# Seven slots for the rows of peer_u and five for those of peer_v, in place of six and six

## The chip, the cores and the metric

One core of one Trainium2 chip runs the kernel. The metric is the device time of one execution in microseconds (us); lower is better. TensorE (PE) multiplies, VectorE (DVE) and ScalarE (ACT) do element-wise work, GpSimd (POOL) issues the indirect transfers (gathers), and SyncE (SP) issues the other loads and stores. All transfers run on the core's 16 DMA engines.

## The reference, cut to what matters

The program is one inference step of a small decoder layer: a short convolution, an RWKV-7 time mix, a layer norm, and then a channel mixer named PEER, for 1024 prompt tokens (8 blocks of 128) and 8 sample tokens. PEER takes most of the time. Each token picks, for each of 8 heads, 16 of 16384 experts, and of each expert it needs one row of `peer_u` and one of `peer_v` (1024 numbers of 4 bytes each):

```
def block(args):
    xc, ic, gc = args
    hu = jnp.einsum('tkd,td->tk', peer_u[ic], xc)
    act = jax.nn.gelu(hu, approximate=False) * gc
    return jnp.einsum('tk,tkd->td', act, peer_v[ic])
```

So a block of 128 tokens needs 8 x 16 = 128 gathers of `peer_u` and as many of `peer_v`. One gather brings one row for each of 128 tokens, 128 x 4 KB = 512 KB.

## The kernel before, in words

The long part of the program is `steady_phase`. It goes in **turns**: a turn is one head of one block, 16 pairs of rows, and each of its 16 steps is called a **slot** here (`a_turn(turn, n, nb, ...)` on every engine, n being the head, `s` the slot). There are 8 blocks x 8 turns, then one short turn for the 8 rows of the sample tokens.

In a slot each engine does this:

- DVE waits for the landing of one u row and forms its dot product with the tokens (L1859 and L1860, an instruction that the profile calls CUSTOM_DVE). It counts the semaphore `dots`. The gates of a turn follow from its dots.
- PE takes the v row of the turn before, at the same slot: it waits for the landing (L1452) and for a diagonal matrix of gates that ACT made, and adds the product to the block's sum in two matmuls of 512 columns (L1458), which the profile shows as four. It counts `v_used`.
- In between all engines do a step of the **front** of the next block: first 58 slots of products of the time mix (L1320, DVE at L1667 and L1676, ACT at L1526), which hand results to and fro between PE, DVE and ACT in every slot; then some 20 slots of norms and of the output projection (`norm_slot`; PE at L1371 with two more such matmuls in a slot); then the queries and the choice of keys (L1389, L1398, L1765 to L1770). In the last block the front is the short one of the sample tokens, and from its sixth turn on there is none; there DVE picks the experts of the sample tokens (`sample_pick`).
- At the change of blocks ACT takes the finished sum out of PSUM (L1591) and DVE normalizes it in the slots of turn 1 (`finish`, L1928).

The rows lie in two rings inside one tensor, `rings`: u has 6 slots and v has 6 (`RING`, L59). POOL fills them in a fixed order, one list that it works off strictly one after the other (L1287 to L1295): in slot s it issues the u gather of the row RING ahead, after DVE has done the dot of slot s, and then the v gather of the row RING ahead in PE's order, after PE has used the v row of slot s:

```
                for s in range(TOPK if dots_left else TOPK + EACH - RING):
                    row = turn * TOPK + s
                    if row + RING < PAIRS_LEFT + EACH:
                        next_u(row)
                    if row - TOPK + RING >= 0:
                        next_v(row - TOPK)
```

`next_u(row)` waits for `dots` to be row + 1 and gathers row + RING (L1273); `next_v(row)` waits for `v_used` (which starts at RING) and gathers row + RING (L1285). The remaining 4 of the 16 slots of `rings`, with 8 more of another tensor, hold the weights of the queries (NW = 12).

## Time and profile before

| | |
|---|---|
| median of 3 runs | 3459.09 us (3457.07 to 3459.7) |
| the profiled execution's own time | 3459.07 us |
| its span in the profile | 3457.3 us |
| busy share of PE, DVE, POOL, ACT | 92%, 70%, 61%, 25% |
| moved by DMA | 1188.71 MB, of these 1099.09 MB by POOL's gathers |

The profile covers one execution. Its span runs from the first to the last instruction; 1.8 us of the execution's time lie outside. A stretch A to B is given in us from the span's start. Gathers start at 598 us; the blocks' turns fill the rest. POOL's busy time in a gather is the writing of its descriptors; the transfer comes after that, and its end is seen where an engine that waits for it starts.

### The profile page before, as it was taken

To read this page: it belongs to the slowest core of one execution; us is meant where nothing else is said; L and a number is where in the kernel's file an instruction comes from. 1 tells how busy PE (TensorE), PEld (TensorE's weight loads), DVE (VectorE), ACT (ScalarE), POOL (GpSimd) and SP (SyncE) were. 2 spreads that over 40 slices of the span, in tenths; PEclk is the share of its full clock that TensorE was granted. 3 is DMA by queue.
4 is the path that set the end of the run, shared out by engine and by line. 5 is a ranking of instruction groups with operands and counts; after the bars stand their busy time and mean duration, and the time that the engine had idled before them with its cause. 6 is when DMAs were issued, how large, how long until landed. Compare 5 with 4: busy or idle time off the path is not lost.

```text
span 3457.3 us, 52925 instructions
## 1 busy us (share of the span) xinstructions
PE 3190.7 (92%) x17635; PEld 1690.7 (49%) x17635; DVE 2406.8 (70%) x5829; ACT 858.8 (25%) x2040; POOL 2117.8 (61%) x2229
## 2 busy tenths in 40 slices
PE   4999998699999999999999999999999999989976
PEld 2665665454644454445444544454445444534522
DVE  5464324866876787678767876787678767877885
ACT  1332111122232222222322232223222222231221
POOL 0002810576677677766776677667766776776665
PEclk9999999899999999999999999999999999999999
DMA  4335232899999999999999999999999999999998
GB/s 158 105 110 146 84 113 92 296 394 359 384 393 407 399 409 402 401 396 408 404 402 392 408 404 402 391 408 405 400 392 408 406 398 389 408 409 370 409 373 317
DMA packets 381788, 1188.71 MB, mean 344 GB/s; under 512 B 49298, under 2 KB 96790, under 8 KB 381392
## 3 DMA queue, kind: packets, MB, share of 16 engines
q0 software_dynamic: 302112, 1099.09, 81.4%
q1 hardware_dynamic: 77680, 84.07, 7.4%
q8 instruction: 145, 2.38, 0.3%
q10 hardware_dynamic: 1728, 2.16, 0.2%
q14 instruction: 123, 1.01, 0.1%
HBM read 1161.67 MB, written 31.94 MB: 345 GB/s over the span
## 4 chain that ended last, share of the span: by engine, by line
PE 47%; DVE 15%; DMA 13%; issue 11%; POOL 4%; DVEq 0%; ACT 0%; POOLq 0%
PE ep_ps L1458 27%; DMA rings<-in_peer_v_dram,idx 10%; PE front_ps L1320 7%; PE ep_ps L322 5%; DVE rings L1860 5%; POOL rings L734 4%; PE front_ps L1371 4%; PE front_ps L1389 2%; DMA rings<-in_peer_u_dram,idx 2%; DVE top_places L1766 1%; DVE top_places L1769 1%; DVE others L1767 1%; DVE top_val L1768 1%; DVE top_idx L1770 1%; DVE top_val L1765 0%
## 5 line engine op out<-in xcount | busy, mean ns | idle before, releaser
L1458 PE MATMUL ep_ps<-rings,diag 128*128 128x512 f32 x4084 | 1986.7, 614 | 134.0 <-DMA rings<-in_peer_v_dram,idx 123.6
L734 POOL DMA_INDIRECT rings<-in_peer_u_dram,idx x1024 | 981.4, 958 | 623.8 <-issue 384.4
L1860 DVE CUSTOM_DVE_ANT_0 rings<-rings,x_ps 128x1024 f32<-128x1024 f32 x1024 | 1238.6, 1212 | 100.4 <-DMA rings<-in_peer_u_dram,idx 84.6
L734 POOL DMA_INDIRECT rings<-in_peer_v_dram,idx x1024 | 987.2, 964 | 372.7 <-issue 285.6
L1458 PEld LDWEIGHTS ep_ps<-rings,diag 128*128 128x128 f32 x4084 | 716.1, 192 | 906.0 <-issue 592.6
L1585 ACT ACTIVATE diag<-ident,act_v 128x128 f32<-128x128 f32 x1021 | 377.0, 394 | 510.7 <-PE ep_ps L1458 506.4
L1389 PEld LDWEIGHTS front_ps<-h1T,wq_ring 128*128 128x128 f32 x1728 | 215.0, 197 | 49.8 <-issue 49.8
L492 PE MATMUL job_ps<-rings,w_ring 128*128 128x352 f32 (+2 forms) x672 | 208.8, 474 | 7.9 <-DMA w_ring<-in_w_in_dram 4.0
L1389 PE MATMUL front_ps<-h1T,wq_ring 128*128 128x128 f32 (+1 forms) x1728 | 214.5, 277 | 1.2 <-issue 1.2
L1564 ACT ACTIVATE q_T<-front_ps 128x128 f32<-128x128 f32 (+1 forms) x144 | 38.3, 266 | 672.2 <-PE front_ps L1389 672.2
L322 PE MATMUL ep_ps<-rings 128*128 128x352 f32 x576 | 197.4, 478 | 0.0
L492 PEld LDWEIGHTS job_ps<-rings,w_ring 128*128 128x128 f32 (+2 forms) x672 | 127.6, 191 | 88.5 <-issue 14.0
L1676 DVE TENSOR_TENSOR r_<-front_ps,r_ 128x256 f32<-128x256 f32 x85 | 36.1, 425 | 156.3 <-PE front_ps L1320 155.9
L1526 ACT ACTIVATE u<-front_ps 128x256 f32<-128x256 f32 x102 | 39.1, 384 | 365.0 <-PE front_ps L1320 356.7
L322 PEld LDWEIGHTS ep_ps<-rings 128*128 128x128 f32 x576 | 103.2, 191 | 51.4 <-issue 6.4
L474 POOL DMA_DIRECT2D scratch_op_first<-alpha x4 | 2.2, 554 | 183.4 <-DVEq L632 183.4
L1570 ACT ACT_TABLE_LOAD x78 | 100.1, 1283 | 1.4
L1398 PEld LDWEIGHTS front_ps<-keysT,q_T 128*128 128x128 f32 (+1 forms) x288 | 50.1, 183 | 97.2 <-issue 97.2
L1526 ACT ACTIVATE n<-front_ps 128x256 f32<-128x256 f32 x85 | 32.6, 383 | 242.0 <-PE front_ps L1320 229.4
L1860 DVE DVE_READ_ACCUMULATOR2_ANT hu<- 128x1 f32 x1024 | 84.8, 83 | 0.0
L1676 DVE TENSOR_TENSOR q_<-front_ps,q_ 128x256 f32<-128x256 f32 x51 | 21.7, 425 | 88.8 <-PE front_ps L1320 83.5
L1398 PE MATMUL front_ps<-keysT,q_T 128*128 128x128 f32 (+1 forms) x288 | 58.3, 285 | 26.9 <-DVE others L1767 20.1
(357 smaller groups left out, 3107.8 us busy)
## 6 DMA issues: line engine op xcount, KB each, us to landing
wq_ring<-scratch_wq_tiles SPq DMA_DIRECT2D x44, 512.0 KB, 6.9
rings<-in_peer_u_dram,idx POOLq DMA_INDIRECT x1024
rings<-in_peer_v_dram,idx POOLq DMA_INDIRECT x1024
ops<-scratch_op_blocks SPq DMA_DIRECT2D x35, 256.0 KB, 8.4
scratch_wq_tiles<-in_w_q_dram SPq DMA_DIRECT2D x16, 512.0 KB, 5.5
w_ring<-in_w_in_dram SPq DMA_DIRECT2D x12, 512.0 KB, 4.1
rings<-in_w_in_dram SPq DMA_DIRECT2D x12, 512.0 KB, 6.6
xrow<-in_x_prompt_dram SPq DMA_DIRECT2D x8, 512.0 KB, 3.7
```

Of the source, the lines that this page charges most:

```text
L322: mm = pe.matmul(t.out_ps[:, unit % 2, 0:COLS3], t.conv.w[:, w % N_CONV_W, kt, :], t.hT[:, kt, third * COLS3:(third + 1) * COLS3], start=k ...
L492: last = pe.matmul(jobs_ps[i % 2][0:m, a, 0:COLS3], w_ring[:, n % NW, k, 0:m], t.hT[:, k, a * COLS3:(a + 1) * COLS3], start=(k == 0), stop ...
L734: return pool.indirect_dma_start(out=ring, out_offset=None, in_=table, in_offset=bass.IndirectOffsetOnAxis(ap=index, axis=0))
L1320: last = pe.matmul(ps(name)[rows, c, :], a[rows, c, :], b[rows, :] if b is eye else b[rows, c, :], start=(n == 0), stop=(n == len(pairs) - 1))
L1371: last = pe.matmul(wide_ps[0:rows, half, :], y_in[:, 0:rows], w_o[:, kt, half * 512:(half + 1) * 512], start=(kt == 0), stop=(kt == KT - 1))
L1389: last = pe.matmul(bank[2 + j % 2][:, 0:rows], w_q(wq_slot[nb, j])[:, kt, :], h1T[:, kt, 0:rows], start=(kt == 0), stop=(kt == KT - 1))
L1398: pe.matmul(score_ps(j)[0:rows, 0:N_KEYS], q[:, j % 2, 0:rows], t.keysT[:, half_head(nb, j), :], start=True, stop=True).then_inc(front_pe. ...
L1458: mm = pe.matmul(out_ps[:, half, :], diag[:, number % DIAGS, :], v[:, row % RING, half * 512:(half + 1) * 512], start=head == 0 and s == 0 ...
L1526: act.activation(copied[name][:, :, :], ps(name), ACT.Copy).then_inc(copies.at(reader[name][1]), 1)
L1570: act.activation(act_v[:, par, cols], hu[:, par, cols], ACT.Gelu).then_inc(gelu_ready, 1)
L1585: act.activation(diag[:, number % DIAGS, :], t.ident[:, :], ACT.Copy, scale=gate).then_inc(diag_ready, 1)
L1860: dve.tensor_tensor_reduce(u[:, row % RING, :], u[:, row % RING, :], x, 1.0, 0.0, ALU.mult, ALU.add, hu[:, par, s:s + 1]).then_inc(dots, 1)
```

## The change

`RING` is split in two: u has seven slots, v has five. Every place that named RING names the ring it means. The sum, 12, and with it NW and the memory, stay the same.

```diff
-RING = 6
+U_RING, V_RING = 7, 5
...
-        u, v = t.rings[:, 0:RING, :], t.rings[:, RING:2 * RING, :]
+        u, v = t.rings[:, 0:U_RING, :], t.rings[:, U_RING:U_RING + V_RING, :]
...
-            for s in range(RING):
+            for s in range(U_RING):
                 gather(pool, u[:, s, :], d["peer_u"][0], idx[:, 0, s:s + 1]).then_inc(u_landed[s], 16)
...
             def next_u(row):
-                after = row + RING
+                after = row + U_RING
...
             def next_v(row):
-                after = row + RING
+                after = row + V_RING
...
-                    pool.wait_ge(v_used, RING + sums_before(row) + 1)
+                    pool.wait_ge(v_used, V_RING + sums_before(row) + 1)
...
-                for s in range(TOPK if dots_left else TOPK + EACH - RING):
+                for s in range(TOPK if dots_left else TOPK + EACH - V_RING):
                     row = turn * TOPK + s
-                    if row + RING < PAIRS_LEFT + EACH:
+                    if row + U_RING < PAIRS_LEFT + EACH:
                         next_u(row)
-                    if row - TOPK + RING >= 0:
+                    if row - TOPK + V_RING >= 0:
                         next_v(row - TOPK)
```

The lists of PE, DVE, ACT and SP have the same instructions in the same order as before; only the slot of the ring that they name differs. POOL's list differs at its two ends. This is the piece of the difference at the start of the gathers (L734 is the helper `gather`; - is before, + is now):

```order
 L1249 COPY samp_o<-samp_o 64x64
-L734 DMA rings<-in_peer_u_dram,idx 128x1024 x17
-L734 DMA rings<-in_peer_v_dram,idx 128x1024
-L734 DMA rings<-in_peer_u_dram,idx 128x1024
-L734 DMA rings<-in_peer_v_dram,idx 128x1024
-L734 DMA rings<-in_peer_u_dram,idx 128x1024
+L734 DMA rings<-in_peer_u_dram,idx 128x1024 x19
 L734 DMA rings<-in_peer_v_dram,idx 128x1024
 L734 DMA rings<-in_peer_u_dram,idx 128x1024
```

Before, 17 u gathers stand ahead of the first v gather; now 19 do. From there on u and v alternate as before, so every v gather in the middle of the list stands behind two more u gathers than it did.

This is the other end of POOL's list, where the u rows (and those of the sample tokens, `samp_idx`) run out:

```order
 L734 DMA rings<-in_peer_v_dram,idx 128x1024
 L734 DMA rings<-in_peer_u_dram,samp_idx 128x1024
-L734 DMA rings<-in_peer_v_dram,idx 128x1024 x9
+L734 DMA rings<-in_peer_v_dram,idx 128x1024 x11
 L734 DMA rings<-in_peer_v_dram,samp_idx 128x1024 x8
```

After the last u gather 19 v gathers are left in place of 17.

## Rows read from the trace of the kernel before

**Rows 1.** The page's first part, busy us by engine, and GB/s in 40 slices.
```profile
PE 3190.7 (92%) x17635; PEld 1690.7 (49%) x17635; DVE 2406.8 (70%) x5829; ACT 858.8 (25%) x2040; POOL 2117.8 (61%) x2229
...
GB/s 158 105 110 146 84 113 92 296 394 359 384 393 407 399 409 402 401 396 408 404 402 392 408 404 402 391 408 405 400 392 408 406 398 389 408 409 370 409 373 317
```

**Rows 2.** The page's chain that ended last, shares of the span by line.
```profile
PE ep_ps L1458 27%; DMA rings<-in_peer_v_dram,idx 10%; PE front_ps L1320 7%; PE ep_ps L322 5%; DVE rings L1860 5%; POOL rings L734 4%; PE front_ps L1371 4%; PE front_ps L1389 2%; DMA rings<-in_peer_u_dram,idx 2%; DVE top_places L1766 1%; DVE top_places L1769 1%; DVE others L1767 1%; DVE top_val L1768 1%; DVE top_idx L1770 1%; DVE top_val L1765 0%
```

**Rows 3.** Who waited for whom: us in total, times, longest us.
```profile
PEld ep_ps L1458 <- DMA rings<-in_peer_v_dram,idx: 280.6, 238, 3.0
...
POOL rings L734 <- DVE hu L1860: 196.4, 230, 7.8
...
POOL rings L734 <- PE ep_ps L1458: 131.0, 214, 4.7
...
PE ep_ps L1458 <- DMA rings<-in_peer_v_dram,idx: 123.6, 183, 2.5
...
DVE rings L1860 <- DMA rings<-in_peer_u_dram,idx: 84.6, 95, 2.3
```

**Rows 4.** A quiet stretch: us, busy of five engines, clock, DMA share, GB/s.
```profile
1390.00:1490.00 100.00, 99.54 (x778) 49.47 (x777) 67.60 (x151) 28.52 (x72) 71.69 (x76) 1.00 1.03 409
```

**Rows 5.** Timeline of POOL in the quiet stretch: start, us, instruction, idle before.
```profile
1395.55 0.94 POOL L734 DMA_INDIRECT rings<-in_peer_u_dram,idx  x1 [0.30 <-issue]
1396.81 0.95 POOL L734 DMA_INDIRECT rings<-in_peer_v_dram,idx  x1 [0.31 <-issue]
```

**Rows 6.** Timeline of PE's weight loads there, the first of each v row.
```profile
1406.18 0.30 PEld L1458 LDWEIGHTS ep_ps<-rings,diag 128*128 128x128 f32 x2 [0.25 <-DMA rings<-in_peer_v_dram,idx]
...
1408.74 0.30 PEld L1458 LDWEIGHTS ep_ps<-rings,diag 128*128 128x128 f32 x2
```

**Rows 7.** Timeline of POOL, the second v gather of the program.
```profile
638.31 0.94 POOL L734 DMA_INDIRECT rings<-in_peer_v_dram,idx  x1 [0.30 <-issue]
```

**Rows 8.** Timeline of PE, the second v row of the program.
```profile
643.74 1.98 PE L1458 MATMUL ep_ps<-rings,diag 128*128 128x512 f32 x4 [0.39 <-DMA rings<-in_peer_v_dram,idx]
```

**Rows 9.** Stretches of the norm slots, as rows 4: first, deepest and last.
```profile
1150.00:1170.00 20.00, 20.00 (x48) 8.80 (x47) 13.40 (x29) 5.87 (x12) 14.31 (x15) 1.00 1.00 380
...
2880.00:2930.00 50.00, 45.65 (x121) 22.08 (x120) 38.55 (x84) 13.28 (x28) 34.65 (x36) 0.93 0.99 374
3110.00:3120.00 10.00, 10.00 (x23) 3.02 (x23) 8.89 (x14) 1.67 (x4) 4.50 (x5) 1.00 0.89 333
```

**Rows 10.** Timeline of PE in the norm slots of one block.
```profile
1495.08 1.88 PE L1458 MATMUL ep_ps<-rings,diag 128*128 128x512 f32 x4
1496.79 1.88 PE L1371 MATMUL front_ps<-w_o,yc_block 128*128 128x512 f32 x4
1498.51 3.60 PE L1458 MATMUL ep_ps<-rings,diag 128*128 128x512 f32 x8
```

**Rows 11.** Timeline of POOL in the same slots.
```profile
1495.31 1.45 POOL L734 DMA_INDIRECT rings<-in_peer_u_dram,idx  x1 [1.13 <-DVE hu L1860]
...
1502.04 0.94 POOL L734 DMA_INDIRECT rings<-in_peer_u_dram,idx  x1 [1.13 <-DVE hu L1860]
```

**Rows 12.** Stretches at the start of a block (turn 1): first and last.
```profile
1370.00:1390.00 20.00, 20.00 (x162) 9.88 (x161) 15.95 (x36) 8.33 (x20) 15.47 (x15) 1.00 0.95 343
...
2760.00:2780.00 20.00, 20.00 (x168) 9.90 (x165) 14.80 (x33) 7.02 (x17) 15.43 (x16) 1.00 0.97 358
```

**Rows 13.** Stretches in the first block, and in the last with no front.
```profile
810.00:860.00 50.00, 49.01 (x207) 23.62 (x208) 36.10 (x70) 14.61 (x29) 29.45 (x31) 1.00 0.92 330
920.00:970.00 50.00, 46.56 (x199) 27.66 (x197) 41.10 (x133) 10.98 (x31) 31.73 (x34) 1.00 0.94 343
3310.00:3340.00 30.00, 20.85 (x42) 7.33 (x43) 26.66 (x72) 7.47 (x17) 17.65 (x19) 0.99 0.86 310
3370.00:3390.00 20.00, 13.55 (x30) 5.09 (x29) 16.40 (x42) 4.36 (x11) 12.68 (x14) 1.00 0.97 361
```

**Rows 14.** Timeline of DVE in the last block, the dot ahead of a pick.
```profile
3301.08 1.22 DVE L1860 CUSTOM_DVE_ANT_0 rings<-rings,x_ps 128x1024 f32<-128x1024 f32 x1 [1.24 <-DMA rings<-in_peer_u_dram,idx]
```

**Rows 15.** Timeline of POOL there.
```profile
3316.65 0.94 POOL L734 DMA_INDIRECT rings<-in_peer_v_dram,idx  x1 [0.30 <-issue]
3322.32 0.94 POOL L734 DMA_INDIRECT rings<-in_peer_u_dram,idx  x1 [4.73 <-PE ep_ps L1458]
```

**Rows 16.** Timeline of PE near the end, a v row.
```profile
3417.04 1.98 PE L1458 MATMUL ep_ps<-rings,diag 128*128 128x512 f32 x4 [0.58 <-DMA rings<-in_peer_v_dram,idx]
```

More of the change, by code:

```diff
@@ L869, in steady_phase @@
         x = flat(x_ps[:, :, :])
-        u_landed = [sem(f"u_landed{s}") for s in range(RING)]
-        v_landed = [sem(f"v_landed{s}") for s in range(RING)]
+        u_landed = [sem(f"u_landed{s}") for s in range(U_RING)]
+        v_landed = [sem(f"v_landed{s}") for s in range(V_RING)]
         wq_loaded = [sem(f"wq_loaded{s}") for s in range(NW)]
@@ L1270, in next_u @@
                 pool.sem_inc(waited_pool, 1)
-                gather(pool, u[:, after % RING, :], d["peer_u"][0], index_of(after)).then_inc(u_landed[after % RING], 16)
+                gather(pool, u[:, after % U_RING, :], d["peer_u"][0], index_of(after)).then_inc(u_landed[after % U_RING], 16)
             def next_v(row):
-                after = row + RING
+                after = row + V_RING
                 if after == 0:
@@ L1451, in a_turn @@
                         row = (turn - 1) * TOPK + s
-                        pe.wait_ge(v_landed[row % RING], (row // RING + 1) * 16)
+                        pe.wait_ge(v_landed[row % V_RING], (row // V_RING + 1) * 16)
                         number = sums_before(row)
@@ L1457, in a_turn @@
                                 pe.wait_ge(sum_read, 2 * old_block + 1 + half)
-                            mm = pe.matmul(out_ps[:, half, :], diag[:, number % DIAGS, :], v[:, row % RING, half * 512:(half + 1) * 512],
+                            mm = pe.matmul(out_ps[:, half, :], diag[:, number % DIAGS, :], v[:, row % V_RING, half * 512:(half + 1) * 512],
                                            start=head == 0 and s == 0, stop=head == H - 1 and s == TOPK - 1)
@@ L1483, in a_turn @@
                         number = sums_before(row)
-                        pe.wait_ge(v_landed[row % RING], (row // RING + 1) * 16)
+                        pe.wait_ge(v_landed[row % V_RING], (row // V_RING + 1) * 16)
                         pe.wait_ge(diag_ready, number + 1)
                         for half in range(2):
-                            mm = pe.matmul(wide_ps[0:NS, half, :], diag[:, number % DIAGS, 0:NS], v[:, row % RING, half * 512:(half + 1) * 512],
+                            mm = pe.matmul(wide_ps[0:NS, half, :], diag[:, number % DIAGS, 0:NS], v[:, row % V_RING, half * 512:(half + 1) * 512],
                                            start=e == 0, stop=e == EACH - 1)
@@ L1582, in diagonal @@
                     number = sums_before((turn - 1) * TOPK + s)
-                    act.wait_ge(v_used, number + 1 + RING - DIAGS)
+                    act.wait_ge(v_used, number + 1 + V_RING - DIAGS)
                     gate = act_v[:, 1 - par, s:s + 1] if s < TOPK else act_v[:, par, s - TOPK:s - TOPK + 1]
@@ L1816, in pick_slot @@
                     if i == PICK_STEPS - 1:
-                        dve.wait_ge(v_used, turn * TOPK - TOPK + RING)
+                        dve.wait_ge(v_used, turn * TOPK - TOPK + V_RING)
                         dve.sem_inc(waited_dve, 1)
@@ L1843, in a_turn @@
                         row = PAIRS_LEFT + e
-                        dve.wait_ge(u_landed[row % RING], (row // RING + 1) * 16)
-                        dve.tensor_tensor_reduce(u[:, row % RING, :], u[:, row % RING, :], x_samp, 1.0, 0.0, ALU.mult, ALU.add,
+                        dve.wait_ge(u_landed[row % U_RING], (row // U_RING + 1) * 16)
+                        dve.tensor_tensor_reduce(u[:, row % U_RING, :], u[:, row % U_RING, :], x_samp, 1.0, 0.0, ALU.mult, ALU.add,
                                                  samp_hu[:, e:e + 1]).then_inc(dots, 1)
@@ L1858, in a_turn @@
                     row = turn * TOPK + s
-                    dve.wait_ge(u_landed[row % RING], (row // RING + 1) * 16)
-                    dve.tensor_tensor_reduce(u[:, row % RING, :], u[:, row % RING, :], x, 1.0, 0.0, ALU.mult, ALU.add,
+                    dve.wait_ge(u_landed[row % U_RING], (row // U_RING + 1) * 16)
+                    dve.tensor_tensor_reduce(u[:, row % U_RING, :], u[:, row % U_RING, :], x, 1.0, 0.0, ALU.mult, ALU.add,
                                              hu[:, par, s:s + 1]).then_inc(dots, 1)
@@ L1884, in a_turn @@
                     if sums:
-                        dve.wait_ge(v_used, turn * TOPK - TOPK + RING)
+                        dve.wait_ge(v_used, turn * TOPK - TOPK + V_RING)
                         dve.sem_inc(waited_dve, 1)
@@ L1909, in take_v @@
                 i = on_dve.index(row)
-                dve.wait_ge(v_landed[row % RING], (row // RING + 1) * 16)
+                dve.wait_ge(v_landed[row % V_RING], (row // V_RING + 1) * 16)
                 acc, gate, first = ((samp_acc, samp_hu[:, row - PAIRS_LEFT:row - PAIRS_LEFT + 1], i == len(LAST_ON_DVE)) if row >= PAIRS_LEFT
@@ L1913, in take_v @@
                 if first:
-                    ins = dve.tensor_scalar(acc, v[:, row % RING, :], gate, None, ALU.mult)
+                    ins = dve.tensor_scalar(acc, v[:, row % V_RING, :], gate, None, ALU.mult)
                 else:
                     dve.wait_ge(v_taken, i)
-                    ins = dve.scalar_tensor_tensor(out=acc, in0=v[:, row % RING, :], scalar=gate, in1=acc, op0=ALU.mult, op1=ALU.add)
+                    ins = dve.scalar_tensor_tensor(out=acc, in0=v[:, row % V_RING, :], scalar=gate, in1=acc, op0=ALU.mult, op1=ALU.add)
                 ins.then_inc(v_taken, 1)
```

16 lines of the change are left out of this document (8 added, 8 removed).

## The prediction

> **What bounds the kernel now.** I read the page's first two parts first [rows 1]. PE is busy for 92% of the span, but the GB/s of the 40 slices stand near 400 from the ninth on, the part with the gathers: what is moved, not what is computed, looks like the limit. A quiet stretch of 100 us shows the full rate, 409 GB/s at a DMA share of 1.03 [rows 4]. One slot needs a u and a v gather, 2 x 512 KB, and 1.049 MB at 409 GB/s take 2.56 us. PE's weight loads for two v rows in a row start 2.56 us apart, the first after a wait for the landing [rows 6]: in quiet stretches the kernel moves exactly as fast as DMA delivers.
>
> The second question is which of the two rings the engines miss. The chain that ended last holds transfers of peer_v with 10% and of peer_u with 2% [rows 2]. The waits say the same: PE's weight loads waited 280.6 us for v in 238 places and PE itself 123.6 us (partly the same time), DVE 84.6 us for u in 95 places [rows 3]. POOL in turn was held 196.4 us by DVE's dots and 131.0 us by PE [rows 3]. So it is v that arrives in the last moment, u seldom.
>
> The third is how much lies in the queue. Counting both lists from the first row, the v gather that POOL starts at 1396.81 [rows 5] brings the row that PE loads at 1408.74 [rows 6]: 11.9 us. With almost nothing ahead of it, the second v gather of the program starts at 638.31 [rows 7] and PE starts on its row at 643.74 [rows 8]: 5.4 us. The difference, 6.5 us, is a queue of some five gathers. It is the cushion that DMA lives on when POOL is held.
>
> **Where the cushion runs out.** Stretches below 409 GB/s, stretch x (1 - rate / 409) of DMA time unused:
> - Norm slots, where PE has two more wide matmuls per slot and is busy without a gap [rows 9]: 1.4 us unused in the first such stretch, 4.3 in the deepest, 1.9 in the last; there are seven, one in each block from the second on. In them four PE records of a v row and four of the projection follow each other, 1.71 us each group [rows 10], so a slot takes up to 3.4 us, and POOL is held by DVE's dots [rows 11].
> - Starts of blocks (turn 1), where DVE also normalizes the old block [rows 12]: 3.2 us in the first, 2.5 in the last of five.
> - The first block, where the front runs faster than later: 9.7 and 8.1 us [rows 13].
> - The last block without a front, where DVE picks for the sample tokens in lumps: 7.3 and 2.4 us [rows 13].
>
> **The change, part by part.** No instruction comes or goes, no byte more is moved, and all lists but POOL's stay the same. POOL's list shifts: a v gather stands two u gathers further back. The condition under which POOL enters a slot (the slot's dot and the slot's v row done) is the same, and so is the number of gathers then issued, 12 ahead. What changes is whose rows they are: measured by what DMA has delivered, a u row comes 2 gathers earlier and a v row 2 gathers later, 2 x 1.28 = 2.56 us either way.
>
> *Quiet stretches: 0.* PE needs v at once, so PE, and with it the front that couples PE and DVE, runs 2.56 us further behind DMA. A ring of five must hold a v gather's way and its 2.0 us on PE [rows 16] within 5 x 2.56 = 12.8 us, so the way shrinks from 11.9 to at most 10.8 us. That is still twice the 5.4 us of an empty queue: DMA hides it. The Trainium skill ("Perfetto Trace Analysis", section What "DMA-bound" means) would go further: for a kernel bound on the DMA engines it names large descriptors as what matters, not the number of buffers. The quiet stretch agrees; whether the rest does is the first rival.
>
> *A. Norm slots: +9.1 us.* PE enters them one slot later against DMA, so the cushion is 2.56 us smaller, and DMA is dry sooner. Where the queue was already empty throughout, the stretch costs the full 2.56 us more; where it was never empty, nothing. The rates of 333 to 380 [rows 9] are those of a queue at its edge, so I take half, 1.3 us, seven times. Bounds: 0 and 17.9 us. The Trainium skill ("DMA: Bandwidth & Descriptors", section Anatomy of one DMA) gives 2.0 us plus bytes over 436 GB/s for a transfer, 3.2 us here, about 4.1 with POOL's 0.94; the trace shows 5.4 us [rows 7, 8], and the measurement decides. By the page each stretch would run dry 1.3 us later, A and B would all but vanish, and the sum would be near +1 us.
>
> *B. Starts of blocks: +3.2 us.* The same price, but POOL is hardly held there and other transfers (the old block's store, the next input) share the stretch, so I take a quarter, 0.65 us, five times. Bounds: 0 and 12.8 us.
>
> *C. First block: +2.6 us.* It is dry for most of 810 to 970 [rows 13], and PE enters it from waiting on v: one full price. Lower bound 0.
>
> *D. Last block without a front: -3 us.* Here DVE and PE are not coupled. DVE enters a pick from waiting for u (1.24 us at 3301.08 [rows 14]), then holds POOL: the u gather at 3322.32 comes 5.7 us after the one before it [rows 15]. The row names PE for this wait, but a u gather waits for dots alone. With u 2.56 us earlier DVE gets through earlier; the unused 7.3 and 2.4 us [rows 13] can give back 2.56 each, 5.1 us, at most. I take 3, since DVE's idle time before the picks is about 1 us a piece.
>
> *E. The end: +1.2 us.* The last u gather lands 2.56 us sooner, but 19 instead of 17 v gathers are left, and PE needs about 1.9 us per row [rows 16]: 3.8 - 2.56. Bounds -2.6 and +3.8.
>
> *Start: 0.* POOL can issue one u gather more before the first dot, but then waits for dots as before, and the first v gather comes one slot later; PE's rows of that turn lie beside DVE's longer work.
>
> Sum: 9.1 + 3.2 + 2.6 - 3 + 1.2 = +13.1 us on the profiled execution's own 3459.07 us (span 3457.3), which is within 0.02 us of the median of the runs: **3472 us**.
>
> **Rivals.**
> 1. *No change* (26%). Bytes and issue conditions are the same, and if the dips come from uneven engines rather than an empty queue, A and B are 0, and C, D and E cancel to about 1: 3460 us. For it: the DMA share stays at 0.95 or more in all but one of these dips [rows 9, 12]. Against: the rate falls with it.
> 2. *Full price* (16%). Every stretch of A and B is dry to the bottom: 17.9 + 12.8 + 2.6 - 3 + 1.2 = +31.5, 3491 us. For it: one slot is two fifths of the cushion. Against: the rates there are still 80% of full.
> 3. *Faster: DVE leads* (13%). POOL is held more by dots than by PE [rows 3], in the norm slots too [rows 11]. If DVE reached those places from waiting for u, a longer u ring would give there what A and B take: -9.1 - 3.2 - 5.1 + 1.2 = -16.2, 3443 us. It decides for this if DVE's dots come to wait for u more often than PE's loads wait for v; now it is 95 places against 238 [rows 3].
> That the change does not do what it says is excluded by POOL's list, which has moved as stated.
>
> **How the numbers follow.** The forecast has 45%. 0.2% is 6.9 us, about what a measurement of this kernel can tell from no change. Slower by more than that takes nearly all of the forecast and rival 2: 60%. The same: rival 1 and the forecast's lower edge, 27%. Faster: rival 3, 13%. The bounds of the terms add up to -7.7 (3451) and +37.1 (3496); to leave out no more than 2 in 10 the range runs from 3453 to 3494 us, which gives up most of rival 3 and the far end of rival 2.
>
> **What would show it.** PE's and its loads' waits for v should grow, DVE's waits for u should shrink well below 84.6 us, and v's way in quiet stretches should be under 11 us. GB/s in the seven norm stretches should fall below those of [rows 9], in 3310 to 3340 rise above 310, and quiet stretches stay at 409. If the rates in the norm slots are unchanged, A was wrong; if POOL is held by PE less than before, the whole reading is.

## The result and the profile after

The changed kernel takes 3482.64 us (median of 4 runs, 3480.54 to 3486.32) against 3458.08 us (3456.39 to 3459.70) for the kernel before on the same chip: ratio 1.0072, 95% interval 1.006 to 1.0085. It is 24.6 us slower. The forecast was +13.1 us, inside a range that reached to 3494. The profiled execution took 3483.3 us, its span is 3481.6, so 24.3 us more span than before.

The page of the kernel after: its busy times, its GB/s in 40 slices, and the chain that ended last.
```profile
PE 3194.8 (92%) x17635; PEld 1684.1 (48%) x17635; DVE 2398.6 (69%) x5829; ACT 859.3 (25%) x2040; POOL 2117.7 (61%) x2229
...
GB/s 157 109 113 152 74 107 112 301 385 364 376 391 405 391 409 388 404 393 407 392 408 387 408 393 402 390 408 388 402 388 409 395 399 379 409 408 362 406 385 304
...
PE ep_ps L1458 29%; DMA rings<-in_peer_v_dram,idx 16%; PE front_ps L1320 8%; PE ep_ps L322 5%; POOL rings L734 5%; PE front_ps L1371 3%; DVE rings L1860 3%; PE front_ps L1389 2%; DVE top_places L1766 0%; DVE top_places L1769 0%; DVE others L1767 0%; PE front_ps L1398 0%; DVE top_val L1768 0%; DVE ep_sums L714 0%; DVE ep_sums L715 0%
```
Against [rows 1] the busy times have hardly moved: no work was added. Against [rows 2] the chain's share of peer_v rises from 10% to 16%, and peer_u is gone from its list.

Who waited for whom in the kernel after (us in total, times, longest us); the last row is from the same view of DVE alone.
```profile
PEld ep_ps L1458 <- DMA rings<-in_peer_v_dram,idx: 344.3, 274, 4.3
...
POOL rings L734 <- PE ep_ps L1458: 190.7, 279, 4.7
POOL rings L734 <- DVE hu L1860: 186.4, 229, 7.8
...
PE ep_ps L1458 <- DMA rings<-in_peer_v_dram,idx: 162.6, 222, 3.8
...
DVE rings L1860 <- DMA rings<-in_peer_u_dram,idx: 19.5, 21, 1.4
```
The rows that answer to [rows 3]: the loads' waits for v went from 280.6 to 344.3 us, PE's from 123.6 to 162.6, POOL's for PE from 131.0 to 190.7, and DVE's for u fell from 84.6 to 19.5.

**Where the 24 us lie.** One line cuts the program into three parts in every trace: L1591, where ACT reads a finished block's sum out of PSUM. It runs first after block 0 and last after block 6. Its group in the view of one source line (duration min/median/max in ns, first and last start in us), before:
```profile
L1591 ACT ACTIVATE h1T<-ep_ps x14: 587/594/599, 1012.6 to 3089.3; 128x512 f32<-128x512 f32 x14
```
and after:
```profile
L1591 ACT ACTIVATE h1T<-ep_ps x14: 588/594/599, 1015.3 to 3113.3; 128x512 f32<-128x512 f32 x14
```
First part 1012.6 against 1015.3: +2.7 us. Middle, six blocks, 3089.3 - 1012.6 = 2076.7 against 2098.0: +21.3 us. Last part, span minus last start, 368.0 against 368.3: +0.3 us. The experiments below are read with the same three numbers.

**The middle, cut by stages.** I cut both traces at the landings of the same v rows, took the rate of each stretch, and counted the unused DMA time as the prediction did: stretch x (1 - rate / 409). That is rate not delivered, not engines standing idle: DMA's busy share, the column before the last, falls only from 1.03 at 409 GB/s to 0.98 at 367. For one of the six blocks, before: two stretches of the change to this block (from the middle of the last turn to the end of turn 0), two of turn 1 and the half turn behind it, and four from turn 4 to the middle of turn 6, in which the norm slots' lateness comes out. Columns as in [rows 4].
```profile
1295.00:1337.00 42.00, 36.75 (x188) 15.26 (x187) 31.12 (x75) 11.53 (x28) 30.95 (x33) 1.00 1.03 409
1337.00:1359.00 22.00, 21.01 (x186) 10.35 (x184) 13.74 (x31) 5.78 (x16) 15.92 (x17) 1.00 1.02 407
1359.00:1379.00 20.00, 19.31 (x148) 9.20 (x144) 15.31 (x34) 7.86 (x18) 13.86 (x15) 1.00 1.01 391
1379.00:1424.00 45.00, 44.89 (x404) 22.81 (x401) 31.13 (x73) 11.59 (x32) 33.07 (x35) 1.00 1.00 389
1466.00:1486.00 20.00, 20.00 (x125) 10.54 (x126) 14.07 (x31) 7.27 (x15) 13.01 (x14) 1.00 1.02 408
1486.00:1507.00 21.00, 21.00 (x50) 9.34 (x49) 19.50 (x38) 5.68 (x12) 14.40 (x15) 1.00 0.99 380
1507.00:1532.00 25.00, 20.92 (x52) 9.65 (x51) 16.70 (x31) 6.54 (x15) 17.66 (x18) 0.96 1.02 393
1532.00:1557.00 25.00, 24.65 (x110) 15.44 (x109) 19.57 (x59) 7.51 (x18) 18.66 (x21) 0.97 1.03 406
```
The same rows after:
```profile
1303.00:1344.00 41.00, 36.00 (x187) 14.93 (x187) 27.44 (x69) 10.57 (x28) 27.91 (x30) 1.00 0.99 382
1344.00:1366.00 22.00, 20.82 (x178) 10.11 (x176) 13.68 (x31) 5.72 (x15) 16.57 (x18) 1.00 1.02 403
1366.00:1386.00 20.00, 19.31 (x148) 9.18 (x144) 15.13 (x34) 7.77 (x18) 13.80 (x15) 1.00 1.01 401
1386.00:1433.00 47.00, 45.77 (x406) 23.23 (x406) 31.14 (x73) 12.04 (x35) 33.75 (x35) 1.00 1.01 394
1473.00:1495.00 22.00, 22.00 (x145) 11.56 (x145) 16.13 (x36) 8.22 (x16) 16.00 (x18) 1.00 1.00 391
1495.00:1517.00 22.00, 22.00 (x53) 9.80 (x52) 20.50 (x41) 5.41 (x13) 15.37 (x16) 1.00 0.98 367
1517.00:1543.00 26.00, 20.80 (x52) 8.59 (x51) 17.45 (x35) 8.73 (x17) 18.15 (x19) 1.00 1.03 399
1543.00:1566.00 23.00, 20.59 (x88) 12.40 (x89) 16.30 (x51) 4.65 (x13) 15.25 (x17) 1.00 1.03 409
```
In this block the change of blocks loses 0.1 and then 3.0 us, turn 1 3.1 and then 2.1, the norm slots 2.7 and then 3.9. From block to block the first two trade places; summed over the six blocks in the same way, with five of the experiments below beside them:

| unused DMA time, us | change of blocks | turn 1 | norm slots | other turns | sum |
|---|---|---|---|---|---|
| before | 0.5 | 13.4 | 20.1 | 1.4 | 35.4 |
| after | 8.6 | 18.3 | 27.2 | 2.5 | 56.6 |
| e3 | 0.4 | 8.7 | 28.6 | 2.1 | 39.7 |
| e4 | 7.1 | 17.5 | 28.6 | 1.8 | 55.0 |
| e6 | 4.4 | 18.8 | 29.5 | 5.2 | 57.9 |
| e7 | 6.8 | 6.5 | 33.8 | 4.6 | 51.7 |
| e9 | 2.8 | 7.0 | 24.0 | 2.7 | 36.5 |

The sum grows by 21.2 us where the middle grew by 21.3. It has to, since both kernels move the same bytes there; what the count adds is the place: 8.1 us where the kernel before lost next to nothing, the change of blocks, 4.9 in turn 1, 7.0 in the norm slots and 1.1 elsewhere.

**What happens at the change of blocks.** DVE and PE there, before: two rows of DVE's timeline, and PE's v row in the first slot of the new block.
```profile
1315.91 1.22 DVE L1860 CUSTOM_DVE_ANT_0 rings<-rings,x_ps 128x1024 f32<-128x1024 f32 x1
...
1319.67 0.43 DVE L1667 TENSOR_TENSOR ud<-front_ps,upper_in 128x256 f32<-128x256 f32 x1 [2.54 <-PE front_ps L1320]
```
```profile
1316.96 1.98 PE L1458 MATMUL ep_ps<-rings,diag 128*128 128x512 f32 x4 [0.57 <-DMA rings<-in_peer_v_dram,idx]
```
and after (DVE, PE, and POOL's list behind it):
```profile
1317.80 1.22 DVE L1860 CUSTOM_DVE_ANT_0 rings<-rings,x_ps 128x1024 f32<-128x1024 f32 x1
...
1326.69 0.43 DVE L1667 TENSOR_TENSOR ud<-front_ps,upper_in 128x256 f32<-128x256 f32 x1 [7.66 <-PE front_ps L1320]
```
```profile
1323.97 1.98 PE L1458 MATMUL ep_ps<-rings,diag 128*128 128x512 f32 x4 [0.58 <-DMA rings<-in_peer_v_dram,idx]
```
```profile
1326.76 0.94 POOL L734 DMA_INDIRECT rings<-in_peer_v_dram,idx  x1 [0.36 <-issue]
1329.85 1.01 POOL L734 DMA_INDIRECT rings<-in_peer_u_dram,idx  x1 [2.15 <-DVE hu L1860]
```
In the last turn of a block nothing couples DVE to PE: no row of DVE waits for PE there. Before, DVE's dot of the new block's first slot starts 1.1 us ahead of PE's v row of that slot (1315.91, 1316.96); after, 6.2 us ahead (1317.80, 1323.97): PE comes later and DVE, with its longer ring, may run further. Then the new block's first front slot makes DVE wait for PE, 7.66 us now and 2.54 before. While DVE stands, no dot is done, POOL stands at the next u gather (2.15 us), and the v gathers that PE will want stand behind it. DMA, which had moved 409 to 412 GB/s from 1305 to 1325, falls to 315 and 312 from 1335 to 1345, just where the tight part of the block begins. Whether the wait itself is the price, e3 and e4 below tell.

### The profile page after: what moved, and what is told of

Read it like the earlier page. It is cut to its first block, busy times and chain, and to the rows that moved or that the text cites. A ratio compares the mean times of both kernels' runs of the same rounds, so it can differ in the third digit from the quotient of the medians.

```text
span 3481.6 us, 52925 instructions
## 1 busy us (share of the span) xinstructions
PE 3194.8 (92%) x17635; PEld 1684.1 (48%) x17635; DVE 2398.6 (69%) x5829; ACT 859.3 (25%) x2040; POOL 2117.7 (61%) x2229
## 4 chain that ended last, share of the span: by engine, by line
PE 49%; DMA 16%; DVE 10%; issue 10%; POOL 5%; DVEq 0%; ACT 0%; POOLq 0%
PE ep_ps L1458 29%; DMA rings<-in_peer_v_dram,idx 16%; PE front_ps L1320 8%; PE ep_ps L322 5%; POOL rings L734 5%; PE front_ps L1371 3%; DVE rings L1860 3%; PE front_ps L1389 2%; DVE top_places L1766 0%; DVE top_places L1769 0%; DVE others L1767 0%; PE front_ps L1398 0%; DVE top_val L1768 0%; DVE ep_sums L714 0%; DVE ep_sums L715 0%
## 5 line engine op out<-in xcount | busy, mean ns | idle before, releaser
L1458 PE MATMUL ep_ps<-rings,diag 128*128 128x512 f32 x4084 | 1990.6, 613 | 175.2 <-DMA rings<-in_peer_v_dram,idx 162.6
L734 POOL DMA_INDIRECT rings<-in_peer_u_dram,idx x1024 | 983.1, 960 | 636.2 <-issue 392.2
L1860 DVE CUSTOM_DVE_ANT_0 rings<-rings,x_ps 128x1024 f32<-128x1024 f32 x1024 | 1235.9, 1210 | 36.7 <-DMA rings<-in_peer_u_dram,idx 19.5
L734 POOL DMA_INDIRECT rings<-in_peer_v_dram,idx x1024 | 987.3, 964 | 385.0 <-issue 255.3
```

Of the source, the lines that this page charges most:

```text
L734: return pool.indirect_dma_start(out=ring, out_offset=None, in_=table, in_offset=bass.IndirectOffsetOnAxis(ap=index, axis=0))
L1458: mm = pe.matmul(out_ps[:, half, :], diag[:, number % DIAGS, :], v[:, row % V_RING, half * 512:(half + 1) * 512], start=head == 0 and s == ...
L1860: dve.tensor_tensor_reduce(u[:, row % U_RING, :], u[:, row % U_RING, :], x, 1.0, 0.0, ALU.mult, ALU.add, hu[:, par, s:s + 1]).then_inc(dot ...
```

## The experiments

The last three columns are the three parts above, in us: for the kernel before itself, for the others the difference from it. A profiled execution can stand a few us off its kernel's median, so the parts show where, and the ratio shows how much.

| kernel | median (before) us | ratio, 95% interval | first part | middle | last part |
|---|---|---|---|---|---|
| before | | | 1012.6 | 2076.7 | 368.0 |
| change: u 7, v 5 | 3482.64 (3458.08) | 1.0072, 1.006 to 1.0085 | +2.7 | +21.3 | +0.3 |
| e1: u 5, v 7 | 3467.25 (3458.46) | 1.0028, 1.0019 to 1.0038 | +2.2 | +1.9 | +3.6 |
| e2: 6, 6, v first | 3458.01 (3458.46) | 1.0001, 0.9992 to 1.0011 | -3.3 | +1.0 | +1.2 |
| e3: 7, 5, v first | 3463.31 (3458.46) | 1.0014, 1.0004 to 1.0023 | +0.7 | +5.0 | -0.8 |
| e4: 6, 5 | 3489.19 (3458.46) | 1.0087, 1.007 to 1.0103 | +7.6 | +19.4 | +5.0 |
| e5: 5, 6 | 3465.17 (3458.31) | 1.0021, 1.0011 to 1.003 | +0.1 | +1.1 | +5.1 |
| e6: 7, 5, v first in turns 3 and 4 | 3488.61 (3458.31) | 1.0086, 1.007 to 1.0103 | +5.3 | +21.5 | +3.5 |
| e7: 7, 5, v first in turns 0 to 2 | 3476.28 (3458.31) | 1.0051, 1.0034 to 1.0067 | +2.8 | +15.2 | +0.1 |
| e8: 7, 4 | 3586.25 (3458.31) | 1.0369, 1.0352 to 1.0386 | +21.1 | +91.3 | +18.7 |
| e9: 7, 5, v first in turns 0 to 4 | 3463.31 (3459.21) | 1.0012, 1.0003 to 1.0022 | +0.6 | +2.0 | +0.7 |
| e10: 7, 4, v first | 3511.05 (3459.21) | 1.0154, 1.0137 to 1.0171 | +5.0 | +37.0 | +9.6 |
| e11: 6, 6, u grows at the end | 3463.55 (3459.21) | 1.0016, 1.0007 to 1.0026 | -1.1 | -0.3 | +5.1 |
| e12: as e11, not for the sample | 3456.82 (3458.23) | 0.9997, 0.9988 to 1.0006 | +0.2 | -0.1 | -3.8 |

**The mirror.** The change with the numbers exchanged:
```diff
-U_RING, V_RING = 7, 5
+U_RING, V_RING = 5, 7
```


> The mirror of the change: five slots for u, seven for v. Theory (cushion): what counts is where a gather stands among DMA's deliveries relative to the engine that wants it. PE wants v in the last moment, DVE had some 2 us to spare on u (median, before the change). With five and seven a v gather comes one gather (2 x 1.28 us) earlier and a u gather as much later, so u becomes the late one: between +3 and +10 us against the kernel before (3461 to 3468), PE's waits for v well under the 163 us of the changed kernel, DVE's waits for u well over its 20 us. Rival S (only v's number of slots counts): the effect turns round, about -20 us (3438). Rival U (any unequal split costs): about +24 us (3482).

+8.8 us, in the theory's range at its upper end: neither does an unequal split as such cost 24 us, nor do more v slots gain. DVE now waits for u 345.5 us in 372 places, PE less for v:
```profile
DVE rings L1860 <- DMA rings<-in_peer_u_dram,idx: 345.5, 372, 2.9
...
PEld ep_ps L1458 <- DMA rings<-in_peer_v_dram,idx: 234.2, 182, 4.9
...
PE ep_ps L1458 <- DMA rings<-in_peer_v_dram,idx: 101.9, 144, 4.1
```
But the middle costs only 1.9 us. The two rings are not alike: v is dear in the coupled blocks, u in the last part (+3.6). The +2.2 of the first part is not found again with the same five u slots in e5 (+0.1).

**Only POOL's order, with six and six.**
```diff
-                    if row + U_RING < PAIRS_LEFT + EACH:
-                        next_u(row)
                     if row - TOPK + V_RING >= 0:
                         next_v(row - TOPK)
+                    if row + U_RING < PAIRS_LEFT + EACH:
+                        next_u(row)
```


> Six and six as before, but POOL issues a slot's v gather before its u gather. Theory (cushion): each v row comes one gather (1.28 us) earlier among DMA's deliveries and each u row 1.28 us later, which is within what DVE has to spare: about -8 us against the kernel before (-3 to -12, so 3446 to 3455). Rival S (only v's number of slots counts): 0 (3458). Rival U (any unequal split costs): 0. Rival O (POOL is now held by PE's v row ahead of its u gather, and DVE starves): +10 us or more, with DVE's waits for u over 150 us.

No change at all: the theory's -8 us fell. The waits show how little their sums say: u's rose from 84.6 to 291.5 us, v's fell from 280.6 to 255.2 [rows 3], and the time stayed.
```profile
DVE rings L1860 <- DMA rings<-in_peer_u_dram,idx: 291.5, 344, 2.7
...
PEld ep_ps L1458 <- DMA rings<-in_peer_v_dram,idx: 255.2, 214, 3.6
```
With six slots v had cushion enough: 1.28 us more of it buys nothing. The cost is a bend, not a line.

**The change with the v gather first.** The same edit of the order on the changed kernel.

> Seven and five as in the change, but a slot's v gather stands before its u gather. POOL's list then has the gathers in the same order as that of the kernel before; what differs is which slot's dot and which slot's v row each waits for. Theory (cushion): v stands one gather later relative to its slot than before instead of two, so about half of the change: +12 us (+7 to +16, so 3465 to 3474). Rival O (only the order of the gathers in POOL's list counts): 0 (3458). Rival S (only v's number of slots counts): +24 us (3482).

+4.9 us, between the theory's half and the rival's nothing. One thing in the expectation is wrong: the list is not that of the kernel before. 18 u gathers stand ahead of the first v gather, between 17 before and 19 in the change, so the v gathers have moved half as far as in the change. With the same seven and five slots, the order in a slot alone decides some four fifths of the cost. That can be counted: between the release of a v slot and the use of the row that goes into it, DMA has time for two gathers per slot of the v ring, less the u gather that stands ahead if u goes first. Call it the room: 2 x 6 - 1 = 11 gathers before, 9 in the change, 10 here. One gather less of it costs 5 us, two cost 24.

**The seventh u slot taken away.**
```diff
-U_RING, V_RING = 7, 5
+U_RING, V_RING = 6, 5
...
-        NW = HELD_Q + ROOM - U_RING - V_RING
+        NW = HELD_Q + ROOM - 12
...
-        more_q = t.rings[:, U_RING + V_RING:ROOM, :].rearrange("p s (k c) -> p s k c", k=KT)
+        more_q = t.rings[:, 12:ROOM, :].rearrange("p s (k c) -> p s k c", k=KT)
```


> Six slots for u, five for v, the twelfth left idle: the seventh u slot of the change is taken away and nothing else. Theory (cushion): PE paces, and where its v rows stand is as in the change, so about as slow as the changed kernel, +24 us against the kernel before, and up to 3 us more, since the 3 us that the longer u ring gave back in the last block go (3482 to 3487). Rival X (it is the u gathers ahead of the v gathers, the seventh u slot itself, that cost): with six u slots the v gather stands one gather earlier in POOL's list, half of the change, +12 us (3470).

+30.7 us, 6 more than the change and 2 beyond the theory's end; rival X's +12 is out. The room is 9, as in the change. And its list of gathers is the very one of e3, with 18 u gathers ahead of the first v gather: the middle costs 19.4 us here and 5.0 there. It is not the order of the list that counts, but what each entry waits for: in e3 a v gather follows right on PE's release, and the u gather that goes with it comes behind. The middle is as slow as in the change (+19.4 and +21.3), so DVE's longer lead at the change of blocks costs 2 us at most. Nor is it PE's lateness against DMA by itself: with the same list PE comes as late in e3 as here. DVE's first front slot of the block shown above, in e3 and in e4:
```profile
1320.52 0.42 DVE L1667 TENSOR_TENSOR ud<-front_ps,upper_in 128x256 f32<-128x256 f32 x1 [5.09 <-PE front_ps L1320]
```
```profile
1330.33 0.42 DVE L1667 TENSOR_TENSOR ud<-front_ps,upper_in 128x256 f32<-128x256 f32 x1 [5.08 <-PE front_ps L1320]
```
DVE waits equally long, and POOL then stands at a u gather for 2.08 and 2.14 us; yet the change of blocks loses 0.4 us over the six blocks in e3 and 7.1 in e4. So the wait is met without loss where v has room for ten gathers, and not where it has nine. The seventh u slot bought 5 us in the first part and 5 us in the last:
```profile
L1591 ACT ACTIVATE h1T<-ep_ps x14: 589/594/599, 1020.2 to 3116.3; 128x512 f32<-128x512 f32 x14
```

**The counterpart.** As e4, with `U_RING, V_RING = 5, 6`.

> Five slots for u, six for v, the twelfth idle: the counterpart of the six and five just measured (+30.7 us), with the same 11 slots in all. The runs so far add up as two costs: one by where v stands in the coupled turns (nothing while a v gather stands no further back than in the kernel before), and one by u in the first block and in the last block without a front (+6 us with five slots). Theory: only the second is paid, +8 us against the kernel before (+5 to +12, so 3463 to 3470). Rival T (the total of slots counts, whoever has them): like six and five, +31 us (3489).

+6.9 us, as the theory said, nearly all of it (+5.1) in the last part; the first block, which the theory named as well, costs nothing (+0.1). Eleven slots cost 7 or 31 us, depending on who lacks the twelfth.

**Which places? Two hybrids, and a third.** On the changed kernel:
```diff
+                    v_first = n in (3, 4)
+                    if v_first and row - TOPK + V_RING >= 0:
+                        next_v(row - TOPK)
                     if row + U_RING < PAIRS_LEFT + EACH:
                         next_u(row)
-                    if row - TOPK + V_RING >= 0:
+                    if not v_first and row - TOPK + V_RING >= 0:
                         next_v(row - TOPK)
```


> Seven and five as in the change, but in the two turns of each block that hold the norm slots (the fourth and the fifth) POOL issues a slot's v gather before its u gather; the other turns as in the change. Term A alone is undone in the main. Theory (A is where most of the time goes): of the 24 us some 13 come back, +11 us against the kernel before (+7 to +15, so 3465 to 3473). Rival B (the starts of blocks are the dear places): +20 us or more (3478).

The other has `n in (0, 1, 2) and turn >= H` as its condition.

> The other way round: seven and five, v gather first only in the first three turns of each block from the second block on. Term B alone is undone in the main. Theory (A holds 16 of the 24 us, B 7): some 5 us come back, +19 us against the kernel before (+15 to +22, so 3473 to 3480). Rival B (the starts of blocks are the dear places): +12 us or less (3470).

The first missed, badly: +30.3 us, as rival B had it; nothing came back, and the norm slots themselves rose from 27.2 to 29.5 us unused. The second came in as expected, +18.0, where rival B had +12 or less. Their sum says that neither place holds the cost by itself: the two hybrids cover turns 0 to 4 between them and give back nothing and 6 us in the middle, while v first in all turns gave back 16 (e3). The count by stages above shows e7's trade: turn 1 falls from 18.3 to 6.5 us unused, and the norm slots rise from 27.2 to 33.8. So I changed the theory: a cushion has to be there before the time mix, because PE cannot build one in it (argued, not shown). The test is one condition, `n < 5`.

> Seven and five, v gather before u gather from the first to the fifth turn of each block (up to the end of the norm slots), u first in the last three. With v first in the fourth and fifth turn alone nothing came back (+30 us). Theory now (the cushion can only be built where PE is faster than DMA: in the last turns of a block; in the turns of the time mix PE is busy for 88 to 90 of 90 us, so what it does not have when it enters them it does not have in the norm slots either): with v first ahead of the time mix the norm slots get their cushion, +8 us against the kernel before (+3 to +13, so 3461 to 3471), near the +5 us of v first throughout. Rival (v first does its good in the last three turns, or in any turn by itself): +18 us or more (3476).

+4.1 us: turns 0 to 4 together give back 19 of the middle's 21 us, and in the count by stages the change of blocks, turn 1 and the norm slots all gain. But the norm slots gain least, 3 us against 11 in turn 1 and 6 at the change of blocks, and in e3, with v first throughout, they lose 28.6 us, more than in the change. So the runs show that v first has to hold over turns 0 to 4 together; that it does so by a cushion for the norm slots is not shown, and e3 speaks against it. What speaks for the theory are the quiet stretches: PE is busy there for 99.54 of 100 us before [rows 4], and for 89.21 of 90 after, at nearly the full rate of DMA; the profile shows no spare time in which it could get ahead. The quiet stretch of the kernel after:
```profile
1400.00:1490.00 90.00, 89.21 (x724) 44.66 (x725) 59.02 (x136) 23.71 (x63) 63.61 (x67) 1.00 1.02 406
```
By this reading, what e6 gives PE in turn 3 comes too late, and what e7 built it takes away just ahead of the norm slots.

**Four v slots.** As e4, with `U_RING, V_RING = 7, 4`.

> Seven slots for u, four for v, one idle: one more slot is taken from v. By shifts of the last v row of each block, a v gather that stands one gather further back than in the kernel before cost about 6 us in the coupled turns, two further back 22 us, so the second gather cost 16, about the full price of 12 stretches x 1.28 us = 15.4. Theory: below that every stretch is dry to the bottom and each further gather costs those 15.4 us; four v slots are two gathers further back than five: +24 + 31 = +55 us against the kernel before (+45 to +65, so 3503 to 3523). Rival L (a v row's way, 5.4 us with an empty queue, no longer fits between a release and its use: the quiet stretches slow down as well): over +100 us, and under 400 GB/s in the quiet stretches.

+127.9 us: rival L, the extrapolated full price is out. The quiet stretch of e8:
```profile
1400.00:1490.00 90.00, 83.26 (x690) 40.79 (x689) 57.43 (x132) 23.04 (x59) 60.18 (x62) 1.00 0.98 369
```
Here there is no cushion left at all. A v gather that POOL starts at 1461.26 is wanted and met at 1467.47, 6.2 us, near the 5.4 us of an empty queue [rows 7, 8]. POOL and PE's weight loads in e8:
```profile
1461.26 0.95 POOL L734 DMA_INDIRECT rings<-in_peer_v_dram,idx  x1 [0.30 <-issue]
```
```profile
1467.47 0.30 PEld L1458 LDWEIGHTS ep_ps<-rings,diag 128*128 128x128 f32 x2 [0.17 <-DMA rings<-in_peer_v_dram,idx]
```
At 369 GB/s a slot takes 2.84 us, so a v slot of the ring goes round once in 11.4 us on average, and PE is busy for only 83.26 of 90 us. Does this round set the pace, and is the u gather ahead part of it?

> Seven slots for u, four for v, one idle, as in the run with +128 us, but a slot's v gather before its u gather. In that run the quiet stretch fell to 369 GB/s: 1.049 MB in 2.84 us, so four slots make a round of 11.4 us from one use of a v slot to the next. Theory (round trip: use on PE, release, POOL, one u gather ahead, transfer, landing, use; DMA keeps its rate as long as the ring's slots x 2.56 us hold it): v first takes the u gather (1.28 us) out of the trip, 10.1 us for four slots x 2.56 = 10.2 us: the quiet stretches are back above 400 GB/s, and the time is +50 us against the kernel before (+35 to +80, so 3493 to 3538). Rival (the transfer alone makes the trip, whatever stands before it): quiet stretches stay near 369 GB/s and the time above 3570.

+51.8 us and 402 GB/s: it does, and it is. The quiet stretch of e10:
```profile
1400.00:1490.00 90.00, 88.57 (x760) 44.16 (x759) 57.18 (x134) 23.46 (x63) 62.76 (x68) 1.00 1.02 402
```
With that the middle of all kernels with one order throughout falls on one curve of the room, whatever the number of u slots:

| room, gathers | 7 | 8 | 9 | 10 | 11 | 12 | 13 |
|---|---|---|---|---|---|---|---|
| kernel | e8 | e10 | change, e4 | e3 | before, e5 | e2 | e1 |
| middle, us | +91.3 | +37.0 | +21.3, +19.4 | +5.0 | 0, +1.1 | +1.0 | +1.9 |

From 11 on it is flat; the change went from the last flat point two steps into the bend.

**An attempt at a faster one.** Six and six, but from row 978 on the u ring also takes the four slots in which the weights of the queries have been used up. Core of the edit:
```diff
+        MORE_U, GROW = 4, 978
+        WIDE = U_RING + MORE_U
...
+        def u_place(row):
+            return row % U_RING if row < GROW else (row - GROW) % WIDE
...
+                lead = U_RING if row < GROW else U_RING + min(MORE_U, (row - GROW) // 2 + 1)
+                while issued_u[0] <= min(row + lead, PAIRS_LEFT + EACH - 1):
```


> Six and six as before up to the third slot of turn 61 (the sixth turn of the last block); from there the u ring grows by the four slots that the weights of the queries have left by then, one more in every second slot. An attempt at a version that beats both: in the last block without a front, five u slots cost some 6 us, seven gave back 3 to 5. Theory (DMA runs dry there because POOL is held behind DVE's picks, and u gathers issued ahead fill it): -6 us against the kernel before (-3 to -10, so 3448 to 3455). Rival (POOL's pace of a gather, about that of DMA, leaves no time to run ahead): 0.

+4.3 us, and neither theory named why. The dip of [rows 13] is filled, 310 to 391 GB/s, but a new one opens after it. Stretches of e11, and POOL's row in it:
```profile
3310.00:3340.00 30.00, 22.24 (x45) 7.75 (x46) 26.63 (x72) 7.74 (x18) 20.57 (x21) 1.00 1.01 391
...
3380.00:3420.00 40.00, 27.32 (x51) 9.86 (x50) 17.76 (x33) 4.92 (x13) 23.91 (x22) 0.87 0.83 304
```
```profile
3387.53 0.94 POOL L734 DMA_INDIRECT rings<-in_peer_u_dram,samp_idx  x1 [7.81 <-DVE hu L1879]
```
The u gathers of the sample tokens now stand further ahead in the list than their expert numbers are ready, and the v gathers stand behind them for 7.8 us. (The row names DVE, but the dot that this gather waits for was done at 3377.5; SP starts the loads of the expert numbers and gates at 3380.98 and 3381.36.) So they were left in their old place:
```diff
-                while issued_u[0] <= min(row + lead, PAIRS_LEFT + EACH - 1):
+                while issued_u[0] <= (row + U_RING if issued_u[0] >= PAIRS_LEFT else row + lead) and issued_u[0] < PAIRS_LEFT + EACH:
```


> As the run before (six and six, the u ring grows by four slots from the third slot of turn 61), but the eight u gathers of the sample tokens stay where they stand in the kernel before, six slots ahead. In the run before POOL stood 7.8 us at the first of them (3387.53), since their expert numbers were not there yet, and the v gathers queued behind it; 3310 to 3340 had risen from 310 to 391 GB/s as expected. Theory: that wait goes and the 6 us of 3310 to 3340 stay: -5 us against the kernel before (-2 to -7, so 3452 to 3457). Rival (the end is set by the sample tokens' expert numbers, whatever DMA has saved ahead of them): 0 (within 2 us).

-1.4 us, ratio 0.9988 to 1.0006: it cannot be told from nothing. That fits the rival, and does not exclude the small end of the theory (-2). 3310 to 3340 is full now, yet 3380 to 3420 stands at 348 GB/s against 388 in the kernel before: of 6.9 us gained in the first stretch (30 x (404 - 310) / 409) 3.9 are lost in the second (40 x (388 - 348) / 409). The kernel before, and e12:
```profile
3380.00:3420.00 40.00, 30.14 (x63) 10.53 (x62) 22.03 (x39) 7.08 (x19) 29.25 (x31) 1.00 1.01 388
```
```profile
3310.00:3340.00 30.00, 22.17 (x45) 7.45 (x44) 26.56 (x73) 7.90 (x18) 21.27 (x23) 1.00 1.02 404
...
3380.00:3420.00 40.00, 31.73 (x68) 11.71 (x66) 19.23 (x36) 6.83 (x20) 27.76 (x27) 1.00 0.95 348
```
No version here beats the kernel before clear of the noise.

## Why the prediction was right, and where it was not

The direction and, in the main, the mechanism were right: v is the ring that PE waits for, the change takes two gathers, 2.56 us, from v's room, and DMA runs dry where engines are uneven. One thing in it was beside the point: the distance that the v gathers moved in POOL's list, on which I built the mechanism, does not decide (e3 and e4 have the same list). The v slots decide, and which gather of a slot goes first. The size was half of what came: 24.6 us lies inside the range because the range was wide, not because the sum was near. By its own steps, with the three parts:

- **Quiet stretches, 0: right in time, wrong in the margin.** 406 GB/s from 1400 to 1490 against 409 [rows 4]. But v's way fell further than to "at most 10.8 us": in the kernel after a v gather starts at 1424.44 and its row is loaded at 1432.62, 8.2 us. POOL's and PE's weight loads' timelines:
```profile
1424.44 0.95 POOL L734 DMA_INDIRECT rings<-in_peer_v_dram,idx  x1 [0.30 <-issue]
```
```profile
1432.62 0.30 PEld L1458 LDWEIGHTS ep_ps<-rings,diag 128*128 128x128 f32 x2
```
  I had set 5.4 us of way and 2.0 us on PE against a ring of 12.8 us. e8 shows what a round really takes, 11.4 us: five slots leave 1.4 us to spare, six leave 15.4 - 11.4 = 4.0. With v first a round is at most 10.4 us (4 x 1.049 MB / 402 GB/s), and five slots leave at least 2.4. That order, 4.0, 2.4, 1.4, is the order of the times, 0, +5, +24. The Trainium skill ("DMA: Bandwidth & Descriptors", section Anatomy of one DMA) would have made the margin larger still: its 2.0 us plus bytes over 436 GB/s give an estimate of 3.2 us for this gather, about 4.1 with POOL's part. The trace does not agree: e8 with its nearly empty queue shows 6.2.
- **A, norm slots, +9.1 us: right in size, the step to it not borne out.** Six of the seven lie in the middle, forecast 7.8 us, and the count gives 20.1 to 27.2, +7.0. But half of 2.56 us per stretch was a guess, and the cost does not go by how far PE has fallen back: in e3, one gather back in place of two, these stretches lose 28.6 us, +8.4. The seventh is that of the sample tokens, 333 GB/s in 10 us before [rows 9]; after it is 280: 1.9 us unused before and 3.2 after, +1.3 as forecast. It and the two stretches that answer to the last of [rows 13], in the kernel after:
```profile
3134.00:3144.00 10.00, 10.00 (x23) 3.03 (x22) 8.89 (x17) 1.74 (x4) 5.13 (x5) 1.00 0.77 280
3334.00:3364.00 30.00, 22.57 (x44) 7.46 (x44) 26.52 (x72) 7.49 (x17) 18.77 (x20) 0.97 0.92 342
3392.00:3412.00 20.00, 15.21 (x32) 5.13 (x31) 17.78 (x42) 4.99 (x12) 13.42 (x15) 1.00 1.00 375
```
- **B, starts of blocks (turn 1), +3.2 us: a little small.** 13.4 to 18.3, +4.9 us. Half of that lies in the first of the six starts, which ran at 409 and 406 GB/s before, so that I did not count it, and at 406 and 386 after: 0.3 us unused became 2.8. The five that I priced lose 2.4 more, near the 3.2.
- **The step that failed is the first, "Quiet stretches: 0", as it was applied to the change of blocks.** The kernel before moves 409 GB/s there, so I counted it among the quiet stretches, and looked for costs only where the rate was low already. 8.1 us came there, the largest piece of the error. DVE waits there for PE, and POOL behind DVE: 7.66 us in place of 2.54 in the block shown. With six u slots (e4) the middle is nearly as slow, and with a DVE wait as long as in e4 but one gather more of room (e3) this place loses 0.4 us, so it is v's room, neither DVE's lead nor the wait alone. How the last missing gather of room empties the queue just there is not shown step by step.
- **C, first block, +2.6 us: the right number for a wrong reason.** The first part grew by 2.7 us, but its dips are not deeper: the stretches of [rows 13] moved to 333 and 347 GB/s, from 330 and 343. It would fit the one-off 2.56 us by which v rows stand further back, but no run shows that apart, and kernels with six v slots and no loss in the middle differ by +0.1 to -3.3 us here (e5, e2); e4 with the same five v slots and no seventh u slot pays 7.6.
- **D, last block without a front, -3 us: right.** 310 became 342 GB/s (7.3 to 4.9 us unused) and 361 became 375 (2.4 to 1.7), -3.0 together.
- **E, the end, +1.2 us: about right.** The last part grew by 0.3 us; without the +1.3 and -3.0 above that leaves +2.0.

Together: +2.6 forecast and +2.7 measured in the first part, 6 x 1.3 + 5 x 0.65 = 11.1 and 21.3 in the middle, 1.3 - 3 + 1.2 = -0.5 and +0.3 in the last. The error is in the middle, 10.2 us: 8.1 at the change of blocks, 1.7 in turn 1, 1.1 in other turns, and -0.8 in the norm slots.

The rivals: *no change* is out; the high DMA share that spoke for it goes together with lost time (0.98 at 367 GB/s). *Full price* priced the middle at 28.2 us (eleven times 2.56); it was 21.3, between it and the forecast. *DVE leads* is out in the coupled blocks: there a seventh u slot gained nothing (+21.3 with it, +19.4 in e4 without), and the sign set for it points the other way, 21 places where DVE's dots wait for u against 274 where PE's loads wait for v. At both ends it does gain, 5 us each. The rule of the Trainium skill that I weighed ("Perfetto Trace Analysis", section What "DMA-bound" means) names large descriptors as what matters and says nothing there of the number of buffers. The quiet stretches agree, 406 GB/s with 12 slots shared 7 and 5; but e8 with four v slots falls to 369 with the same descriptors, so the ring must first cover a round.

## What to carry to other kernels

When one in-order list fills two rings, count for each ring the whole round of a slot (use, release, the issuing engine, the gathers ahead in the list, transfer, use) against slots x the time per step; the cost of a slot less bends up sharply where the two meet, and a ring with margin gains nothing from another slot. Before pricing a smaller cushion at the dips of the trace, look also at the places with full rate where loosely coupled engines become tightly coupled again: here a new dip opened there.

## What the runs showed that I had not expected

- A round of a v slot takes 11.4 us (e8), although a gather's way with an empty queue takes 5.4 us and PE's use 2.0: 4 us lie in between, and one u gather of 1.28 us is part of it (e10).
- POOL can hardly build a queue. It issues gathers 1.25 us apart when nothing holds it, in e8 at 1461.26 and, behind it, 1462.51 and 1463.77, and DMA takes 1.28 us for each. After a hold the queue grows by some 0.03 us per gather, so a cushion is lost in one slot and won back only over many. The rows of e8's POOL:
```profile
1462.51 0.95 POOL L734 DMA_INDIRECT rings<-in_peer_u_dram,idx  x1 [0.30 <-issue]
1463.77 0.94 POOL L734 DMA_INDIRECT rings<-in_peer_v_dram,idx  x1 [0.30 <-issue]
```
- 344 and 372 waits of DVE for u (e2, e1) went with 1 and 2 us in the middle, 274 of PE's loads for v (the change) with 21: the sum of an engine's waits says little of their price.
